# A hybrid encoder on one core: the last weight remainder of each fast step is computed later on VectorE

## The chip, the cores and the metric

The kernel runs on one core of one Trainium2 chip. The metric is the device time in microseconds (us); the kernel before takes 1527.58 us, the median of three runs from 1526.54 to 1527.63 us. The engines are TensorE (PE in the rows; PEld is its weight load), VectorE (DVE), ScalarE (ACT), GpSimd (POOL) and SyncE (SP), which issues most of the DMA loads.

## The reference

Two layers of a pre-norm encoder on 512 tokens of width 1024, in float32. Each layer mixes a latent-attention branch and a bidirectional state-space branch, and ends in a gated feed-forward block of width 2816. Only that block is touched here:

```python
def _swiglu(x, w_gate, w_up, w_down):
    return (jax.nn.silu(x @ w_gate) * (x @ w_up)) @ w_down

x = x + _swiglu(_rmsnorm(x, norm2_g[l]), w_ffn_gate[l], w_ffn_up[l], w_ffn_down[l])
```

## The kernel before, in words

**Precision.** A float32 product is made of three matmuls on a reduced type: every operand is split into a high part and a remainder ("low"), and high by high, high by low and low by high are summed in PSUM. The high part of a weight (`wh`) is a copy on ScalarE; the remainder (`wl`) is a subtraction on VectorE, source minus high part.

**Fast steps.** The first 10 of 22 column blocks of the feed-forward block in layer 0, and all 22 in layer 1, are computed by a seven-product scheme of the Strassen kind (`fast_pairs`). A step q handles one weight tile (gate for even q, up for odd q) of a block pair, against inputs that were combined once before. Its 1024x256 weights come as two slabs of 128x1024 (512 KB each). VectorE adds quarters of the slabs (`sums_first`, `sums_last` into `wsum`), and four operand tiles are split: `low(0)` straight from the first slab, `low(1)` and `low(2)` from the sums, and `corner_low` for the last quarter of the second slab, 512 columns. The products are called P1 to P7, each of 12 matmuls of 256 columns. P2 and P1 need `low(0)`, P5 and P6 `low(1)`, P3 and P7 `low(2)`, and P4 needs `corner_low`.

**Order on TensorE in step q:** P2, P1, P5 of step q, then P4 of step q-1 (`corner(q-1)`), then P6, P3, P7 of step q. P4 of q-1 also waits for `other_sums(q-1)` on VectorE, which empties its bank (the semaphore c22_done).

**Order on VectorE** is written out by hand in `fast_pairs`: `other_sums(q-1)` (lines 1803, 1806), `low(2, q)` (1723), `sums_first(q+1)` (1708, 1710), `first_sum(q)` (1798), `corner_low(q)` (1728), `low(0, q+1)` (1723), `sums_last(q+1)` (1714, 1716), `fast_scaled(q-1)` (1813 or 1816), `low(1, q+1)` (1723), and in even steps `rest(q-1)` (1821). So the slabs of step q+2 are first read in step q+1, by `sums_first(q+2)`.

**Loads.** The staging ring holds four slabs, that is two steps: two slots are in `stage`, two in `stage_more`. SyncE loads the slabs of step q+2 into the slots of step q, in order: the first slab after `sums_last(q)` and `low(0, q)`, the second one after `corner_low(q)` too (the wait on `op_lo[3]`, line 660). The queue of SyncE is strictly in order, so a slab whose slot is free still waits behind the one ahead of it.

**Parts.** The 32 steps come in four parts: 0 to 9 (layer 0), and 10 to 17, 18 to 25, 26 to 31 (layer 1), each followed by the down projection of its columns. At the last step of a part `low(0)` and `low(1)` of a next step are replaced by the remainders of two down slabs (`last_low`, line 1734), and no `sums_first` is issued, so `sums_first` for slabs that a `corner_low` of the same part has to free occurs 8, 6, 6 and 4 times, 24 in all.

Of the kernel before, what the change touches and what calls it, by code (L numbers as in the profile page):

```python
# [82 lines left out]
def first_of(h):  # L83
    return 2 * PARTS[h][0]


def last_of(h):
    return 2 * (PARTS[h][0] + PARTS[h][1]) - 1


def pair_slab(q):
    return 2 * q + (EARLY + KT * (part_of(q) - 1) if part_of(q) else 0)
# [52 lines left out]
def build(nc, xT, stream, gcols, gqk, grows, dskip, params, cmat, rope, ident_in, out):  # L145
    with ExitStack() as ctx:
# [232 lines left out]
        def fast_stage(z):  # L379
            return stage_more[:, z % 4, :] if z % 4 < 2 else stage[:, z % 4 - 2, :]  # L380
# [9 lines left out]
        def pair_slot(q, i):  # L390
            return ((LAST if layer_of(q) else S_HEAD) + i) % RING
# [1069 lines left out]
        def _(dve):  # L1461
# [241 lines left out]
            def sums_first(q):  # L1703
                a, b = fast_stage(pair_slab(q)), fast_stage(pair_slab(q) + 1)
                fast_loaded(pair_slab(q))
                fast_loaded(pair_slab(q) + 1)
                dve.drain()
                tt(wsum[:, 0, :], b[:, 0:QT], b[:, QT:2 * QT], ADD)
                dve.drain()
                tt(wsum[:, 1, :], wsum[:, 0, :], a[:, QT:2 * QT], ADD).then_inc(s12_ready, 1)  # L1710

            def sums_last(q):
                a, b = fast_stage(pair_slab(q)), fast_stage(pair_slab(q) + 1)
                tt(wsum[:, 3, :], a[:, QT:2 * QT], b[:, 0:QT], ADD)
                dve.drain()  # L1715
                tt(wsum[:, 2, :], wsum[:, 1, :], a[:, 0:QT], ADD).then_inc(s34_ready, 1)

            def low(i, q):
                s = pair_slot(q, i)
                source = (fast_stage(pair_slab(q)), wsum[:, 0:2, :].rearrange("p i c -> p (i c)"),  # L1720
                          wsum[:, 2:4, :].rearrange("p i c -> p (i c)"))[i]
                dve.wait_ge(op_hi[i], q + 1)
                tt(wl[:, s, :], source, wh[:, s, :].bitcast(F32), SUB).then_inc(op_lo[i], 1)  # L1723

            def corner_low(q):
                s = pair_slot(q, 3)
                dve.wait_ge(op_hi[3], q + 1)
                tt(wl[:, s, 0:QT], fast_stage(pair_slab(q) + 1)[:, QT:2 * QT], wh[:, s, 0:QT].bitcast(F32), SUB)\
                    .then_inc(op_lo[3], 1)

            def down_low(h, m):
                s, w = fast_slot(m), 2 * PARTS[h][1] * P
                dve.wait_ge(wh_ready, plain(h, m) + 1 - RAW)
                tt(wl[:, s, 0:w], fast_stage(down_slab(h, m))[:, 0:w], wh[:, s, 0:w].bitcast(F32), SUB).then_inc(wl_ready, 1)

            def last_low(h, m):
                if h:
                    down_low(h, m)
# [56 lines left out]
            def first_sum(q):  # L1795
                dve.wait_ge(p_copied, q + 1)
                dve.wait_ge(prod_done, DONE[q, "P2"])
                tt(tile_of(q)[:, 0, 0:HTOK], ps[:, 2 + q % 2, 0:HTOK], part_sums[:, q % 2, 0, :], SUB).then_inc(c11_done, 1)

            def other_sums(q):  # L1800
                dve.wait_ge(prod_done, DONE[q, "P3"])
                dve.wait_ge(two_copied, q + 1)
                tt(tile_of(q)[:, 0, HTOK:SEQ], part_sums[:, q % 2, 2, :], ps[:, 6 + q % 2, 0:HTOK], SUB)
                dve.wait_ge(prod_done, DONE[q, "P7"])
                dve.wait_ge(five_copied, q + 1)
                tt(tile_of(q)[:, 1, HTOK:SEQ], part_sums[:, q % 2, 1, :], ps[:, 4 + q % 2, 0:HTOK], ADD).then_inc(c22_done, 1)

            def fast_scaled(q):
                i = q // 2
                dve.wait_ge(c21_copied, q + 1)  # L1810
                dve.drain()
                if q % 2 == 0:
                    tt(act_[:, i % 2], act_[:, i % 2], RS[:, None, :].broadcast_to([P, 2, SEQ]), MUL).then_inc(gn_ready, 1)
                else:
                    dve.wait_ge(silu_ready, hid_count(i))
                    tt(up[:, i % 2], up[:, i % 2], act_[:, i % 2], MUL).then_inc(hid_ready, 1)  # L1816

            def rest(q):
                i, (high, rem) = q // 2, hid_pair(q)
                dve.wait_ge(hidh_ready, hid_count(i))  # L1820
                tt(rem, up[:, i % 2], high.bitcast(F32), SUB).then_inc(hidl_ready, 1)

            def fast_pairs(l, h):
                first, last = first_of(h), last_of(h)
                for q in range(first, last + 1):
                    if q > first:
                        other_sums(q - 1)
                    low(2, q)
                    if q < last:
                        sums_first(q + 1)  # L1830
                    first_sum(q)
                    corner_low(q)
                    if q < last:
                        low(0, q + 1)
                        sums_last(q + 1)
                    else:
                        last_low(h, 0)
                    if q == OPENS[l] + 1:
                        dve.wait_ge(rms_ready, 3 * l + 3)
                    if q > first:  # L1840
                        fast_scaled(q - 1)
                    if q < last:
                        low(1, q + 1)
                    else:
                        last_low(h, 1)
                    if q == OPENS[l]:
                        dve.wait_ge(rms_ready, 3 * l + 2)
                        dve.reciprocal(rscol[:], rscol[:]).then_inc(rs_ready, 1)
                    if q > first and q % 2 == 0:
                        rest(q - 1)  # L1850
                other_sums(last)
                last_low(h, 2)
                fast_scaled(last)
                last_low(h, 3)
                rest(last)
# [21 lines left out]
            for l in range(0, DEPTH):  # L1877
# [328 lines left out]
                fast_head(l)  # L2206
                if l + 1 < DEPTH:
                    fast_pairs(l, 0)
                    def x_rest(m):
                        dve.wait_ge(xh_ready, KT + m + 1)  # L2210
# [67 lines left out]
                else:  # L2278
                    for h in range(1, len(PARTS)):
                        fast_pairs(l, h)  # L2280
                        fast_down(h)
# [654 lines left out]
```

## Time and profile before

| | before |
|---|---|
| median of three runs | 1527.58 us |
| the profiled execution's own time | 1527.63 us |
| its span | 1525.8 us |
| PE busy | 1485.0 us (97%) |
| DVE busy | 1155.0 us (76%) |
| ACT busy | 704.4 us (46%) |
| granted TensorE clock, mean | 0.992 |

The span is the time from the first to the last record; the execution's own time is 1.8 us more. Busy shares are means over stages that are very different: the fast steps fill about 101 us of layer 0 and 220 us of layer 1. In a timeline row the columns are start, duration, engine, line, operation and what it writes and reads, and in brackets the idle time of that engine just before it with what ended it. Durations of neighbours overlap a little, so the distance between starts is what an instruction costs.

### The profile page before, as it was taken

The numbers are of one execution on the slowest core, as the hardware profiler recorded it, in microseconds if no ns is written. First come the engines' busy times: TensorE is split into PE (matmuls) and PEld (weight loads), VectorE is DVE, ScalarE is ACT, GpSimd is POOL, SyncE is SP. The second block draws the span as 40 slices with busy tenths as digits, with TensorE's granted clock in tenths as the row PEclk, the third lists the DMA queues.
The fourth block names the chain that finished last, engine by engine and source line by source line (L and its number), as shares of the span: only waits on it lengthen the run. The fifth ranks groups of instructions, "written<-read, shape, count | busy, mean of one in ns | idle before, by whom it ended". The sixth has DMA issues, their size and how long they took to land.

```text
span 1525.8 us, 24125 instructions
## 1 busy us (share of the span) xinstructions
PE 1485.0 (97%) x9324; PEld 1236.5 (81%) x9324; DVE 1155.0 (76%) x1642; ACT 704.4 (46%) x1219; POOL 313.7 (21%) x188
## 2 busy tenths in 40 slices
PE   8999999999999999999999999999999999999998
PEld 3555887778799987788878888877787998998997
DVE  5998888678899789885752972586788995796694
ACT  5463168743565621333232313587436552453351
POOL 0000053454200440000444423444541000000000
PEclk9999999999999999999999989999999999999999
DMA  7578720233233322455358632102331333233232
GB/s 252 159 232 311 254 70 1 66 102 109 69 111 98 127 97 98 168 169 165 87 169 304 207 124 84 56 1 71 110 106 61 111 123 99 83 112 125 70 107 101
DMA packets 73506, 189.59 MB, mean 124 GB/s; under 512 B 23600, under 2 KB 32176, under 8 KB 69296
## 3 DMA queue, kind: packets, MB, share of 16 engines
q1 hardware_dynamic: 41952, 145.18, 28.4%
q10 hardware_dynamic: 31440, 42.87, 9.1%
q8 instruction: 74, 1.21, 0.3%
q14 instruction: 40, 0.33, 0.1%
HBM read 155.52 MB, written 32.51 MB: 123 GB/s over the span
## 4 chain that ended last, share of the span: by engine, by line
PE 76%; DVE 12%; ACT 3%; DVEq 3%; issue 3%; POOLq 1%; POOL 1%; ACTq 0%; DMA 0%; SPq 0%
PE ps L2288 21%; PE ps L2290 20%; PE ps L2289 20%; PE ps L2431 7%; PE ps L2525 2%; PE ps L2470 1%; DVE wl L1723 1%; PE ps L2502 1%; PE ps L2301 1%; ACT prob L1375 1%; DVE up L1816 1%; ACT wh L806 1%; DVEq L1715 1%; PE ps L2516 1%; DVE nmx L2148 1%
## 5 line engine op out<-in xcount | busy, mean ns | idle before, releaser
L708 POOL TENSOR_TENSOR wl<-stage,wh 128x1024 fp32r<-128x1024 f32 x92 | 238.8, 2600 | 644.0 <-ACT wh L806 457.2
L2288 PE MATMUL ps<-XH,wh 128*128 128x256 f32 x896 | 254.4, 284 | 8.2 <-DVE wl L1723 5.1
L806 ACT ACTIVATE wh<-stage 128x1024 fp32r<-128x1024 f32 (+2 forms) x166 | 166.5, 1007 | 201.3 <-PE ps L2290 98.7
L2290 PE MATMUL ps<-XH,wl 128*128 128x256 f32 x896 | 252.4, 282 | 0.0
L2289 PE MATMUL ps<-XLr,wh 128*128 128x256 f32 x768 | 216.1, 281 | 0.0
L2288 PEld LDWEIGHTS ps<-XH,wh 128*128 128x128 f32 x896 | 169.5, 189 | 12.4 <-issue 5.6
L2290 PEld LDWEIGHTS ps<-XH,wl 128*128 128x128 f32 x896 | 169.6, 189 | 0.0
L2289 PEld LDWEIGHTS ps<-XLr,wh 128*128 128x128 f32 x768 | 145.0, 189 | 0.1
L2431 PE MATMUL ps<-X,slabs 128*128 128x512 f32 x224 | 102.5, 613 | 4.7 <-DMA X<-in_xT 4.7
L2288 PE MATMUL ps<-hid1h,wh 128*128 128x512 f32 x240 | 95.0, 396 | 0.0
L2289 PE MATMUL ps<-hid1l,wh 128*128 128x512 f32 x240 | 94.9, 396 | 0.0
L2290 PE MATMUL ps<-hid1h,wl 128*128 128x512 f32 x240 | 94.9, 395 | 0.0
L2431 PEld LDWEIGHTS ps<-X,slabs 128*128 128x128 f32 x224 | 43.0, 196 | 57.3 <-issue 51.0
L2288 PE MATMUL ps<-xgh,wh 128*128 128x512 f32 x208 | 84.6, 407 | 0.6 <-DVE xgl L1482 0.6
L2290 PE MATMUL ps<-xgh,wl 128*128 128x512 f32 x208 | 82.3, 396 | 0.0
L2289 PE MATMUL ps<-xgl,wh 128*128 128x512 f32 x208 | 82.2, 395 | 0.0
L1723 DVE TENSOR_TENSOR wl<-wsum,wh 128x1024 fp32r<-128x1024 f32 x64 | 78.1, 1221 | 3.5 <-ACT wh L806 3.4
L2288 PE MATMUL ps<-xg2h,wh 128*128 128x512 f32 x192 | 77.7, 405 | 3.1 <-DVE wl L2244 2.4
L806 ACT ACTIVATE wh<-wsum 128x1024 fp32r<-128x1024 f32 x64 | 67.4, 1054 | 23.8 <-PE ps L2290 21.2
L2289 PE MATMUL ps<-xg2l,wh 128*128 128x512 f32 x192 | 76.6, 399 | 0.0
L2290 PE MATMUL ps<-xg2h,wl 128*128 128x512 f32 x192 | 76.5, 399 | 0.0
L1863 DVE TENSOR_TENSOR scaled_down<-ps,RS 128x512 f32<-128x512 f32 x24 | 16.6, 691 | 53.4 <-PE ps L2290 53.4
(372 smaller groups left out, 3684.5 us busy)
## 6 DMA issues: line engine op xcount, KB each, us to landing
stage<-in_stream SPq DMA_DIRECT2D x166, 512.0 KB, 3.5
stage_more<-in_stream SPq DMA_DIRECT2D x46, 512.0 KB, 3.5
CPTR<-ctd_scr ACTq DMA_DIRECT2D x6, 1664.0 KB, 8.9
slabs<-in_stream SPq DMA_DIRECT2D x17, 512.0 KB, 5.2
InT<-in_scr ACTq DMA_DIRECT2D x6, 1024.0 KB, 7.9
ctd_scr<-CPp SPq DMA_DIRECT2D x4, 1152.0 KB, 7.6
in_scr<-BPI SPq DMA_DIRECT2D x4, 1024.0 KB, 4.6
ctd_scr<-CPp ACTq DMA_DIRECT2D x3, 1152.0 KB, 7.2
```

The costliest lines, as they stand in the source:

```text
L708: pool.tensor_tensor(wl[:, s, :], slab_stage(n), wh[:, s, :].bitcast(F32), ALU.subtract).then_inc(wl_ready, 1)
L806: return act.activation(o, i, ACT.Copy, **kw)
L1375: act.activation(prob[e][:], ps[:, a % 2, :], ACT.Exp, bias=nmx[:, e:e + 1], accum_out=psm[:, hp % 2, u:u + 1]).then_inc(exp_ready, 1)
L1715: dve.drain()
L1723: tt(wl[:, s, :], source, wh[:, s, :].bitcast(F32), SUB).then_inc(op_lo[i], 1)
L1816: tt(up[:, i % 2], up[:, i % 2], act_[:, i % 2], MUL).then_inc(hid_ready, 1)
L1863: tt(scaled_down[:, m % 2, :], ps[:, m % 2, :], RS[:], MUL).then_inc(down_read, 1)
L2288: pe.matmul(o, wt[0], x[0], start=start, stop=False, skip_group_check=onto)
L2289: pe.matmul(o, wt[0], x[1], start=False, stop=False, skip_group_check=onto)
L2290: return pe.matmul(o, wt[1], x[0], start=False, stop=stop, skip_group_check=onto)
L2431: return pe.matmul(o, raw_slab(n)[:, k * P:(k + 1) * P], X[:, k, :], start=start, stop=stop)
L2525: last = pe.matmul(ps[:, 6 + gi, q * NCH:(q + 1) * NCH], CP[h, r, 2 * q + d, at:at + P], S[h, r, 2 * q + d, :], start=False, stop=(d == 1 ...
```

## The change

The call `corner_low(q)` moves, within the same step, from behind `first_sum(q)` to behind `low(1, q+1)` (or `last_low(h, 1)` in the last step of a part). Its semaphore waits and increments are the same.

```diff
                     first_sum(q)
-                    corner_low(q)
                     if q < last:
                         low(0, q + 1)
                         sums_last(q + 1)
...
                         low(1, q + 1)
                     else:
                         last_low(h, 1)
+                    corner_low(q)
                     if q == OPENS[l]:
                         dve.wait_ge(rms_ready, 3 * l + 2)
```

The function it calls is unchanged:

```python
            def corner_low(q):
                s = pair_slot(q, 3)
                dve.wait_ge(op_hi[3], q + 1)
                tt(wl[:, s, 0:QT], fast_stage(pair_slab(q) + 1)[:, QT:2 * QT], wh[:, s, 0:QT].bitcast(F32), SUB)\
                    .then_inc(op_lo[3], 1)
```

On VectorE an even step inside a part (first part) reads as follows before the change; 1728 is `corner_low(q)`, the rows of 1723 are `low(0, q+1)` and `low(1, q+1)`:

```order
L1708 TENSOR_TENSOR wsum<-stage 128x512
L1710 TENSOR_TENSOR wsum<-wsum,stage 128x512
L1798 TENSOR_TENSOR act<-ps,part_sums 128x256
L1728 TENSOR_TENSOR wl<-stage_more,wh 128x512
L1723 TENSOR_TENSOR wl<-stage,wh 128x1024
L1714 TENSOR_TENSOR wsum<-stage 128x512
L1716 TENSOR_TENSOR wsum<-wsum,stage 128x512
L1816 TENSOR_TENSOR up<-up,act 128x1024
L1723 TENSOR_TENSOR wl<-wsum,wh 128x1024
L1821 TENSOR_TENSOR hid1l<-up,hid1h 128x1024
```

And so after it:

```order
L1798 TENSOR_TENSOR act<-ps,part_sums 128x256
L1723 TENSOR_TENSOR wl<-stage,wh 128x1024
L1714 TENSOR_TENSOR wsum<-stage 128x512
L1716 TENSOR_TENSOR wsum<-wsum,stage 128x512
L1816 TENSOR_TENSOR up<-up,act 128x1024
L1723 TENSOR_TENSOR wl<-wsum,wh 128x1024
L1728 TENSOR_TENSOR wl<-stage_more,wh 128x512
L1821 TENSOR_TENSOR hid1l<-up,hid1h 128x1024
L1803 TENSOR_TENSOR act<-part_sums,ps 128x256
L1806 TENSOR_TENSOR act<-part_sums,ps 128x256
L1723 TENSOR_TENSOR wl<-wsum,wh 128x1024
L1708 TENSOR_TENSOR wsum<-stage_more 128x512
```

Five instructions that stood behind `corner_low` now stand ahead of it; behind it, up to the next `sums_first` (the last row), four are left. In an odd step there is no 1821, and three are left (first part again):

```order
 L1813 TENSOR_TENSOR act<-act,RS 128x1024
 L1723 TENSOR_TENSOR wl<-wsum,wh 128x1024
+L1728 TENSOR_TENSOR wl<-stage,wh 128x512
 L1803 TENSOR_TENSOR up<-part_sums,ps 128x256
 L1806 TENSOR_TENSOR up<-part_sums,ps 128x256
```

The order of instructions on TensorE, ScalarE, GpSimd and SyncE is the same in both kernels.

## Rows read from the trace of the kernel before

**Rows 1.** The page, busy time of TensorE over the span
```profile
PE 1485.0 (97%) x9324; PEld 1236.5 (81%) x9324; DVE 1155.0 (76%) x1642; ACT 704.4 (46%) x1219; POOL 313.7 (21%) x188
```

**Rows 2.** Stretch, us, busy PE, PEld, DVE, ACT, POOL, clock, DMA: three pairs, part 0
```profile
438.00:499.00 61.00, 60.58 (x509) 60.06 (x508) 57.77 (x76) 34.55 (x56) 0.00 (x0) 1.00 0.32 104
```

**Rows 3.** Timeline of TensorE where P4 of an even step begins
```profile
448.39 0.28 PE L2290 MATMUL ps<-XH,wl 128*128 128x256 f32 x1
448.81 0.36 PE L2288 MATMUL ps<-XH,wh 128*128 128x256 f32 x1
449.01 0.28 PE L2289 MATMUL ps<-XLr,wh 128*128 128x256 f32 x1
449.13 0.28 PE L2290 MATMUL ps<-XH,wl 128*128 128x256 f32 x1
```

**Rows 4.** Timeline of VectorE, an even step and the beginning of the next two
```profile
441.12 0.69 DVE L1728 TENSOR_TENSOR wl<-stage_more,wh 128x512 fp32r<-128x512 f32 x1 [0.23 <-ACT wh L806]
...
448.25 0.42 DVE L1806 TENSOR_TENSOR act<-part_sums,ps 128x256 f32<-128x256 f32 x1
...
449.89 0.69 DVE L1708 TENSOR_TENSOR wsum<-stage_more 128x512 f32<-128x512 f32 x1
...
467.03 1.23 DVE L1821 TENSOR_TENSOR hid1l<-up,hid1h 128x1024 fp32r<-128x1024 f32 x1
...
470.14 0.69 DVE L1708 TENSOR_TENSOR wsum<-stage_more 128x512 f32<-128x512 f32 x1
```

**Rows 5.** Timeline of VectorE, the odd step between them
```profile
451.60 0.68 DVE L1728 TENSOR_TENSOR wl<-stage,wh 128x512 fp32r<-128x512 f32 x1
452.20 1.22 DVE L1723 TENSOR_TENSOR wl<-stage_more,wh 128x1024 fp32r<-128x1024 f32 x1
...
457.16 0.42 DVE L1803 TENSOR_TENSOR up<-part_sums,ps 128x256 f32<-128x256 f32 x1
...
458.19 1.23 DVE L1723 TENSOR_TENSOR wl<-wsum,wh 128x1024 fp32r<-128x1024 f32 x1 [0.28 <-ACT wh L806]
459.51 0.69 DVE L1708 TENSOR_TENSOR wsum<-stage 128x512 f32<-128x512 f32 x1
```

**Rows 6.** Waits of SyncE's queue (total, times, longest), and one issue
```profile
SPq L660 <- DVE wl L1728: 264.1, 32, 18.4
```
```profile
441.90 0.33 SPq L654 DMA_DIRECT2D stage_more<-in_stream  x1
```

**Rows 7.** Time to landing: into stage_more; then those issued at 353.18 and 353.55
```profile
DMA to landing us min/median/max: 3.3/3.5/7.6
```
```profile
stage<-in_stream SPq DMA_DIRECT2D x1, 512.0 KB, 3.8
...
stage_more<-in_stream SPq DMA_DIRECT2D x1, 512.0 KB, 4.7
```

**Rows 8.** Timeline of VectorE, the first three steps of three parts
```profile
425.26 0.17 DVE L1848 RECIPROCAL rscol<-rscol 128x4 f32<-128x4 f32 x1
...
439.10 0.69 DVE L1708 TENSOR_TENSOR wsum<-stage 128x512 f32<-128x512 f32 x1
```
```profile
1185.33 0.17 DVE L1848 RECIPROCAL rscol<-rscol 128x4 f32<-128x4 f32 x1
...
1198.49 0.69 DVE L1708 TENSOR_TENSOR wsum<-stage 128x512 f32<-128x512 f32 x1
```
```profile
1306.73 0.70 DVE L1728 TENSOR_TENSOR wl<-stage_more,wh 128x512 fp32r<-128x512 f32 x1 [0.71 <-ACT wh L806]
...
1310.98 0.42 DVE L1803 TENSOR_TENSOR act<-part_sums,ps 128x256 f32<-128x256 f32 x1
...
1324.58 0.69 DVE L1708 TENSOR_TENSOR wsum<-stage 128x512 f32<-128x512 f32 x1
```

**Rows 9.** Timeline of VectorE, behind the last step of the last part
```profile
1492.34 1.23 DVE L1821 TENSOR_TENSOR hid1l<-up,hid1h 128x1024 fp32r<-128x1024 f32 x1 [0.26 <-ACT hid1h L806]
1495.32 0.69 DVE L1863 TENSOR_TENSOR scaled_down<-ps,RS 128x512 f32<-128x512 f32 x1 [1.76 <-PE ps L2290]
```

## The prediction

> **What bounds the kernel now.** I read the page first, then the busy time by stretch, then the timelines of TensorE and VectorE side by side, then the waits of SyncE's queue. TensorE is busy 97% of the span [rows 1], so anything that makes it wait is paid in full. In the steps that the change touches it is busy 60.58 of 61.00 us, and VectorE 57.77 of them [rows 2]: the reader is to see that both engines are full there, VectorE nearly as much as TensorE. A pair of steps lasts 470.14 - 449.89 = 20.25 us, from one `sums_first` to the one two steps later [rows 4].
>
> Who leads shows at the start of P4 of an even step. TensorE starts a matmul each 0.12 us, as at 449.01 and 449.13, but here it goes from 448.39 to 448.81 and on to 449.01: 0.30 + 0.08 = 0.38 us lost [rows 3]. It resumes 0.14 us after the end of line 1806 on VectorE (448.25 + 0.42 = 448.67), which is `other_sums` of the same step, whose semaphore P4 needs [rows 4]. There are 12 such gaps in the four parts, of which one stands here. So at that point VectorE is late, and each us added to it in a step arrives at TensorE undiminished. VectorE itself idles only 0.23 us ahead of `corner_low` in even steps [rows 4] and 0.28 us ahead of `low(2)` after odd ones [rows 5]; its own work in a pair is 20.25 - 0.28 - 0.23 = 19.74 us, TensorE's 20.25 - 0.38 = 19.87 us.
>
> **The change, part by part.** No instruction is added or removed; 32 instances of one subtraction move back.
>
> *What it gives.* In even steps `corner_low` no longer stands waiting for ScalarE's copy: 0.23 us. `fast_scaled` and the activation behind it come 0.60 us earlier (the pitch of the moved instruction, 452.20 - 451.60 [rows 5]), so the copy that `low(2)` waited for is earlier, and its 0.28 us go. Together 0.51 us a pair on VectorE, more than the gap on TensorE. If nothing else changed, the 12 gaps would go: 12 x 0.38 = 4.6 us.
>
> *What it costs.* P4 does not wait for the later remainder: `corner_low(q)` still stands ahead of `other_sums(q)`, for which P4 waits anyway. The one who does is SyncE. All 32 loads of a second slab are released by line 1728 [rows 6], in the trace 0.09 us after its end (441.12 + 0.69 = 441.81, issue at 441.90 [rows 4, 6]). That slab belongs to step q+2, and VectorE reads it in `sums_first(q+2)`, still in step q+1. Now it lands around 441.90 + 3.5 = 445.4 and is read at 449.89, 4.5 us of cover. After the change:
>
> - The instruction starts 7.27 - 0.60 = 6.67 us behind `sums_first`: an odd step takes 457.16 - 449.89 = 7.27 us from there to line 1803 [rows 4, 5], all of which now precedes it but its own pitch. In an even step the same work precedes it.
> - It ends 0.69 us later, the load is issued 0.09 us after that, and lands L later. The median is 3.5 us and the least 3.3 [rows 7]. SyncE then issues the next slab right behind it, as its slot has been free for a while. The nearest case in the trace is the load at 353.18, followed by two others within a us: 3.8 us [rows 7]. I take L = 3.65, between the two, with 3.4 and 3.9 as ends.
> - From landing to the start of line 1708 I take 0.1 us, like the 0.09 of SyncE; bounds 0 and 0.2.
>
> So a `sums_first` can follow the one before no sooner than 6.67 + 0.69 + 0.09 + 3.65 + 0.1 = 11.2 us. What lies beside the load on VectorE is too short: from the end of `corner_low` to `sums_first` it has 470.14 - 467.03 - 0.09 = 3.02 us of work in an even step [rows 4] and 459.51 - 457.16 - 0.28 - 0.09 = 1.98 us in an odd one [rows 4, 5], against 0.09 + 3.65 + 0.1 = 3.84. It idles 0.8 and 1.9 us. The pair becomes 2 x 11.2 = 22.4 us, which is 2.15 more than 20.25. TensorE needs 19.87 and follows.
>
> On the slab behind another in one ring: DMA: Bandwidth & Descriptors, HWDGE ordering, in the Trainium skill, says that each DMA engine consumes descriptors in ring order; by this the slab behind should not slow the one in front and L would be 3.5, the sum 24 x 0.15 = 3.6 us less. The row at 353.18 says 3.8. The same page, Anatomy of one DMA, has a fit for the other issue path of about 2.0 us plus the bytes over 436 GB/s, which as an estimate from the page is 3.2 us for 512 KB, and the sum would be 24 x 0.45 = 10.8 us less; the trace's own median of 3.5 speaks against it.
>
> *The sum, by parts.* In the first step of a part there is some slack, so I place the first `corner_low` by the rows. Part 0: it now ends where the reciprocal stood, less 0.60, plus 0.69: 425.26 + 0.09 = 425.35; `sums_first` follows at + 3.84 = 429.2 and the next at + 11.2 = 440.4, against 439.10 before: 1.3 us late [rows 8]. Part 1 in the same way: 1185.33 + 0.09 + 3.84 + 11.2 = 1200.5 against 1198.49: 2.0 [rows 8]. Part 2: in its first step the idle 0.71 us also go: 1310.98 - 0.71 + 0.09 + 3.84 + 11.2 = 1325.4 against 1324.58: 0.8 to 0.9 [rows 8]; part 3 begins with the same pattern: 0.9. That is 5.1 us for two waits in each part, 8 of the 24. The 16 others come in 3 + 2 + 2 + 1 = 8 further pairs: 8 x 2.15 = 17.2. Off go the 0.23 us of idle time in the last even step of each part: 4 x 0.23 = 0.9. The last step of a part also frees its slot later, here for the fourth down slab, whose copy on ScalarE stands ahead of the copy of the hidden columns. In the last part VectorE's remainder of these ends at 1493.57, and the sum that needs them is read at 1495.32, so there is little cover [rows 9]; that may cost 0 to 1 us, I take 0.5. Sum: 5.1 + 17.2 - 0.9 + 0.5 = 21.9 us. The saving of 4.6 us is not to be added: the gaps that it would close are wider now, and the part of it that VectorE keeps is in the 11.2. Against the profiled execution's own 1527.63 us, 0.05 above the median of the runs, this makes 1549.5 us.
>
> **Rivals.**
>
> *Hidden after all, faster.* If the load were back before VectorE asks, only the gain is left: 1527.6 - 4.6 = 1523 us. For it: the 19.74 against 19.87 us. Against it: this needs a landing within 3.02 - 0.19 = 2.8 us in even and 1.8 us in odd steps, and the shortest landing recorded is 3.3 [rows 7]. The point from which it decides is L = 1.8; up to 2.8 only the odd steps wait. Chance 0.03.
>
> *Waits and gains cancel.* If a wait in an early step were swallowed by slack that I don't see (TensorE running ahead on VectorE), only a few pairs would carry it, and with the gain the time would be 1525 to 1531. Against it: the gaps at P4 recur in every pair, so there is no slack to swallow it. Chance 0.03.
>
> *The two slabs share the DMA engines, clearly slower.* If their data interleave, the first lands when the pair does. The load issued 0.37 us behind the one at 353.18 took 4.7 us [rows 7], so it landed 5.07 us after the first was issued. With L = 5.07 a turn is 1.42 us longer, 24 x 1.42 = 34 us more, 1584; with a third of it, 1561. For it: a load into `stage_more` took as much as 7.6 [rows 7]. Against it: the first of the three took 3.8. Chance 0.07 for over 1559.
>
> *The change does not do what it says.* The order rows show the move in every step and no other engine's order altered, so I give it no chance of its own.
>
> **How the numbers follow.** The forecast has 0.87. Its own range: L from 3.4 to 3.9 and the release from 0 to 0.2 move a turn by -0.35 to +0.35, times 24 that is 8.4 us either way: 1541 to 1558. That holds most of its chance; I reach to 1559 for the sharing of engines and leave out the rest. Of no change this kernel can tell about 0.2%, 3 us. Slower by more: 0.87 + 0.07 = 0.94 and a bit of the cancelling case; within: 0.03; faster: 0.03.
>
> **What would show it.** VectorE waiting ahead of line 1708 for the DMA into `stage` or `stage_more`, 24 times, in turn about 0.8 us after even and 1.9 us after odd steps; `sums_first` each 11.2 us; no idle time of VectorE ahead of 1728 inside the parts; the second slab issued right after line 1728 and the next slab right behind it; TensorE's gap ahead of P4 grown, and a new one ahead of P5, as `low(1)` comes late; the rest of the program as before. No wait at 1708 would break the forecast; waits of the same number with another length would mean that L was mis-sized.

## The result: slower, and by the mechanism of the forecast

| | before | after |
|---|---|---|
| median | 1527.06 us (4 runs) | 1551.79 us (1546.35 to 1552.27, 4 runs) |
| profiled execution's own time | 1527.63 us | 1550.33 us |
| its span | 1525.8 us | 1548.5 us |

The ratio is 1.0156, with a 95% interval of 1.0132 to 1.018. The forecast was 1549.5 us with a range of 1541 to 1559.

The page of the changed kernel: busy time over the span, then the chain that ended last by engine. The first answers to [rows 1].

```profile
PE 1491.1 (96%) x9324; PEld 1238.2 (80%) x9324; DVE 1155.0 (75%) x1642; ACT 707.2 (46%) x1219; POOL 311.8 (20%) x188
...
PE 59%; DVE 21%; DMA 6%; DVEq 5%; issue 4%; ACT 3%; ACTq 1%; POOLq 1%; POOL 1%; SPq 0%
```

The chain of the kernel before:

```profile
PE 76%; DVE 12%; ACT 3%; DVEq 3%; issue 3%; POOLq 1%; POOL 1%; ACTq 0%; DMA 0%; SPq 0%
```

VectorE does the same 1155.0 us of work. The transfers, which had 0% of the chain before (and VectorE 12%), now have 6% of it, and VectorE has 21%. The busy time of the same stretch as in [rows 2], with the same columns:

```profile
438.00:499.00 61.00, 56.04 (x454) 54.12 (x454) 49.93 (x67) 31.45 (x50) 0.00 (x0) 1.00 0.30 104
```

TensorE has 454 matmuls in these 61 us where it had 509, at the same granted clock. So the loss is time without work, and not slower work. The waits of VectorE, and the wait of SyncE's queue that answers to [rows 6] (total in us, times, longest):

```profile
DVE wsum L1708 <- DMA stage<-in_stream: 25.2, 12, 2.4
DVE wsum L1708 <- DMA stage_more<-in_stream: 16.2, 12, 2.3
SPq L660 <- DVE wl L1728: 353.8, 32, 21.4
```

There are 24 waits ahead of `sums_first`, 41.4 us in all. In the kernel before there is none of them, while VectorE waited for ScalarE's copies ahead of 1728 and of 1723:

```profile
DVE wl L1728 <- ACT wh L806: 14.9, 14, 2.1
...
DVE wl L1723 <- ACT wh L806: 3.4, 12, 0.3
```

Both entries are gone from the list of the changed kernel. 41.4 - 18.3 = 23.1 us, against a span that grew by 22.7; smaller entries moved too (ahead of 1734 from 0.9 to 3.8 us).

One turn, on VectorE's timeline, first behind an even step, then behind an odd one:

```profile
440.73 0.69 DVE L1708 TENSOR_TENSOR wsum<-stage 128x512 f32<-128x512 f32 x1 [2.09 <-DMA stage<-in_stream]
...
447.39 0.68 DVE L1728 TENSOR_TENSOR wl<-stage_more,wh 128x512 fp32r<-128x512 f32 x1
447.99 1.22 DVE L1821 TENSOR_TENSOR hid1l<-up,hid1h 128x1024 fp32r<-128x1024 f32 x1
...
452.00 0.69 DVE L1708 TENSOR_TENSOR wsum<-stage_more 128x512 f32<-128x512 f32 x1 [0.99 <-DMA stage_more<-in_stream]
...
459.03 0.69 DVE L1728 TENSOR_TENSOR wl<-stage,wh 128x512 fp32r<-128x512 f32 x1
...
463.76 0.69 DVE L1708 TENSOR_TENSOR wsum<-stage 128x512 f32<-128x512 f32 x1 [2.24 <-DMA stage<-in_stream]
...
475.13 0.69 DVE L1708 TENSOR_TENSOR wsum<-stage_more 128x512 f32<-128x512 f32 x1 [1.08 <-DMA stage_more<-in_stream]
```

From 440.73 to the start of 1728 are 6.66 us (6.67 forecast). It ends at 448.07. SyncE issues the load 0.09 us later and the next slab right behind it; the two lines below it give their times to landing:

```profile
448.16 0.33 SPq L654 DMA_DIRECT2D stage_more<-in_stream  x1
448.58 0.38 SPq L654 DMA_DIRECT2D stage<-in_stream  x1
...
stage_more<-in_stream SPq DMA_DIRECT2D x1, 512.0 KB, 3.7
stage<-in_stream SPq DMA_DIRECT2D x1, 512.0 KB, 4.6
```

448.16 + 3.7 = 451.86, and `sums_first` starts at 452.00. The turns (from one `sums_first` to the next) are 11.27, 11.76 and 11.37 us here, and 11.05 to 11.54 us elsewhere from the third step of a part on. The 11.76 holds a stall of 0.44 us ahead of line 1716, put down to issue, which appears once in this profile.

TensorE waits where the forecast put it. Its timeline, the first matmuls of a product, with the idle time before them:

```profile
447.53 0.39 PE L2288 MATMUL ps<-XH,wh 128*128 128x256 f32 x1 [0.20 <-DVE wl L1723]
450.02 0.36 PE L2288 MATMUL ps<-XH,wh 128*128 128x256 f32 x1 [0.81 <-DVE act L1806]
...
470.57 0.38 PE L2288 MATMUL ps<-XH,wh 128*128 128x256 f32 x1 [0.73 <-DVE wl L1723]
```

The one at 450.02 is P4 of an even step, which lost 0.38 us in the kernel before [rows 3]; it now waits 0.81 us. Those at 447.53 and 470.57 are P5, which waits for `low(1)` and did not wait before.

By parts, from the first `sums_first` (1708) to `other_sums` (1806) of the last step but one:

| part | before | after | more | forecast |
|---|---|---|---|---|
| 0 | 89.70 us | 98.04 us | 8.34 | 7.5 |
| 1 | 68.77 | 74.67 | 5.90 | 6.1 |
| 2 | 69.99 | 75.07 | 5.08 | 5.0 |
| 3 | 49.76 | 53.00 | 3.24 | 2.8 |
| sum | 278.22 | 300.78 | 22.56 | 21.4 |

The forecast of a part is its lateness at the third step, plus 2.15 us for each further pair, less 0.23. The four stretches grow by nearly as much as the span (22.7 us), but outside them there are further differences, which cancel. The last step of part 0, from one 1806 to the next, takes 8.40 us instead of 6.51, and the stretches behind the parts are shorter by 0.5, 0.6, 0.6 and 0.1 us.

The 1.9 us go with a meeting of VectorE and GpSimd. The first two lines are of the changed kernel, the last two of the one before:

```profile
517.62 2.38 POOL L708 TENSOR_TENSOR wl<-stage_more,wh 128x1024 fp32r<-128x1024 f32 x1 [122.64 <-ACT wh L806]
517.74 3.35 DVE L1723 TENSOR_TENSOR wl<-wsum,wh 128x1024 fp32r<-128x1024 f32 x1
...
509.34 1.22 DVE L1723 TENSOR_TENSOR wl<-wsum,wh 128x1024 fp32r<-128x1024 f32 x1
509.75 3.08 POOL L708 TENSOR_TENSOR wl<-stage_more,wh 128x1024 fp32r<-128x1024 f32 x1 [114.81 <-ACT wh L806]
```

`low(2)` starts 0.12 us behind GpSimd's subtraction and takes 3.35 us instead of 1.22; `corner_low`, at 522.66 behind another one at 522.49, takes 2.90 us (1.17 before). split_load, below, shows the same two (3.36 and 2.89 us, last step 8.41 us). No run isolates it.

### The profile page after: what moved, and what is told of

The parts are those of the page before. It is cut to its first block, busy times and chain, and to the rows that moved or that the text cites. A ratio compares the mean times of both kernels' runs of the same rounds, so it can differ in the third digit from the quotient of the medians.

```text
span 1548.5 us, 24125 instructions
## 1 busy us (share of the span) xinstructions
PE 1491.1 (96%) x9324; PEld 1238.2 (80%) x9324; DVE 1155.0 (75%) x1642; ACT 707.2 (46%) x1219; POOL 311.8 (20%) x188
## 4 chain that ended last, share of the span: by engine, by line
PE 59%; DVE 21%; DMA 6%; DVEq 5%; issue 4%; ACT 3%; ACTq 1%; POOLq 1%; POOL 1%; SPq 0%
PE ps L2288 15%; PE ps L2290 15%; PE ps L2289 15%; PE ps L2431 6%; DVE wl L1723 4%; DMA stage_more<-in_stream 3%; DMA stage<-in_stream 3%; PE ps L2525 2%; PE ps L2470 1%; DVEq L1715 1%; DVE wsum L1708 1%; DVE wsum L1716 1%; PE ps L2502 1%; DVE wsum L1714 1%; DVE wl L1728 1%
## 5 line engine op out<-in xcount | busy, mean ns | idle before, releaser
L2288 PE MATMUL ps<-XH,wh 128*128 128x256 f32 x896 | 257.8, 288 | 23.2 <-DVE wl L1723 12.2
L1921 DVE TENSOR_TENSOR gates<-ps,RS 128x512 f32<-128x512 f32 x32 | 21.9, 690 | 45.7 <-PE ps L2290 41.5
```

The source lines that it names most:

```text
L1921: tt(gates[:, g, :], ps[:, gate_bank(l, g), :], RS[:], MUL).then_inc(gate_free, 1)
L2288: pe.matmul(o, wt[0], x[0], start=start, stop=False, skip_group_check=onto)
```

## The experiments

Two theories are weighed. **L**: the price is the load of the second slab, which `corner_low` releases. **O**: the price is the new order of VectorE's and ScalarE's work itself. Each kernel was timed beside 29 or 30 runs of the kernel before, of 1523.0 to 1531.8 us, medians 1526.88 in the first group, 1527.66 in the second and 1528.13 in the third.

### late_release: the old order, the late load

```diff
                 if i:
                     sp.wait_ge(op_lo[3], q + 1)
+                    if q < last_of(part_of(q)):
+                        sp.wait_ge(op_lo[1], q + 2)
```

> The order on VectorE is that of the kernel before; only SyncE's wait for the second slab of a step is later: it also waits for low(1) of the next step, so the load goes out about where it does in the changed kernel. Theory L (the late load is the cost): the turn is 7.35 + 0.09 + 3.7 + 0.2 = 11.3 us, VectorE waits ahead of sums_first as in the changed kernel, time 1546 to 1553 us. Rival O (the order of work on VectorE and ScalarE is the cost): the order is the old one, so 1526 to 1529 us and no wait ahead of sums_first of over 0.5 us.

Measured: 1552.59 us (1551.02 to 1554.27), ratio 1.0164, interval 1.0143 to 1.0185. The waits of VectorE (lines are shifted by two: 1710 is the first sum, 1730 `corner_low`):

```profile
DVE wsum L1710 <- DMA stage<-in_stream: 20.9, 12, 1.8
DVE wsum L1710 <- DMA stage_more<-in_stream: 15.7, 12, 2.2
DVE wl L1730 <- ACT wh L808: 7.3, 8, 1.3
```

The old order with a late load costs what the change costs. O is refuted: its time was 1526 to 1529 us.

### own_quarter: the new order, the load not tied to it

```diff
-                if i:
-                    sp.wait_ge(op_lo[3], q + 1)
...
+            def corner_quarter(q):
+                sp.dma_start(crn[:, q % 2, :], stream[LAST + pair_slab(q) + 1, :, QT:2 * QT])\
+                    .then_inc(crn_loaded[q % 2], 16)
...
+            def next_quarter(q, stop):
+                if q + 2 < stop:
+                    sp.wait_ge(op_lo[3], q + 1)
+                    corner_quarter(q + 2)
...
-                tt(wl[:, s, 0:QT], fast_stage(pair_slab(q) + 1)[:, QT:2 * QT], wh[:, s, 0:QT].bitcast(F32), SUB)\
+                tt(wl[:, s, 0:QT], crn[:, q % 2, :], wh[:, s, 0:QT].bitcast(F32), SUB)\
```

> The order on VectorE is that of the changed kernel, but the quarter of a slab that corner_low and its copy on ScalarE read comes by a further load of 256 KB into a buffer of its own, so that the second slab's slot is free after sums_last and low(0), as the first one's. Theory L: no wait ahead of sums_first, the gaps of TensorE ahead of P4 close, 12 x 0.38 = 4.6 us less than the kernel before, 1522 to 1525 us. Rival O: the late remainder costs what it costs in the changed kernel, 1545 to 1552 us. Rival G (the gain is not there, as TensorE is held by something else once VectorE is early): 1526 to 1529 us.

Measured: 1524.37 us (1517.45 to 1526.87, 12 runs), ratio 0.9974, interval 0.9959 to 0.9989. The order of the changed kernel is faster than the old one once the load of the second slab does not hang on it. The busy time of the same stretch:

```profile
438.00:499.00 61.00, 61.00 (x518) 61.00 (x517) 58.48 (x78) 37.14 (x56) 0.00 (x0) 1.00 0.39 134
```

518 matmuls and no idle time of TensorE, though the transfers moved 134 GB/s instead of 104. The forecast's 4.6 us for the closed gaps lie within the interval, which is 1.7 to 6.3 us.

### behind_sums and behind_scaled: earlier places

`corner_low(q)` behind `sums_last(q+1)`, ahead of `fast_scaled(q-1)`:

```diff
                     first_sum(q)
-                    corner_low(q)
...
                     else:
                         last_low(h, 0)
+                    corner_low(q)
                     if q == OPENS[l] + 1:
```

> corner_low moves only behind sums_last, ahead of fast_scaled. Theory L: from its end to the next sums_first VectorE has 3.02 + 2.28 = 5.3 us of work in even and 1.98 + 2.28 = 4.26 in odd steps, against about 4.0 that the load takes with its two releases: no wait. The idle 0.23 us ahead of corner_low goes, the 0.28 ahead of low(2) stays, so a pair takes 20.0 us for 20.25: 12 x 0.23 = 2.8 us less than before, 1524 to 1526 us. Rival O: the later the worse, half of the loss of the changed kernel, 1535 to 1541 us.

Measured: 1523.48 us (1518.47 to 1525.61), 0.5 us under the range I gave, ratio 0.9969, interval 0.9956 to 0.9982. Run again beside other runs of the kernel before:

> The same kernel as behind_sums, again, beside other runs of the kernel before. If its gain is real (theory L: the idle 0.23 us ahead of corner_low goes and the load is covered), a ratio of 0.997 to 0.999; if it was the spread of the runs, 0.999 to 1.001.

Measured: 1523.87 us, ratio 0.9974, interval 0.9961 to 0.9988. The gain is real, and this later place is no worse than the old one, where O wanted half the loss. Its waits for transfers ahead of 1708, in the second profile:

```profile
DVE wsum L1708 <- DMA stage_more<-in_stream: 2.6, 4, 0.9
DVE wsum L1708 <- DMA stage<-in_stream: 0.8, 2, 0.5
```

Six are left of 24, four of them into `stage_more`, once in each part.

One place later, behind `fast_scaled`, ahead of `low(1)`:

```diff
                         fast_scaled(q - 1)
+                    corner_low(q)
                     if q < last:
                         low(1, q + 1)
```

> corner_low moves behind fast_scaled, ahead of low(1). Theory L: cover is 3.02 + 1.14 = 4.16 us in even steps and 1.98 + 1.14 = 3.12 in odd ones, against about 4.0: about 0.9 us of wait in each odd step and none in even ones, the two idle times of VectorE (0.23 and 0.28) go, so a pair takes 19.74 + 0.9 = 20.6 us, 0.4 more than before: 8 pairs and the beginnings of the parts, 1528 to 1534 us. Rival O: two thirds of the loss, 1540 to 1546 us.

Measured: 1525.34 us (1520.12 to 1528.36), ratio 0.9981, interval 0.9965 to 0.9996. Two odd steps and the even one between, on VectorE's timeline:

```profile
460.23 0.69 DVE L1708 TENSOR_TENSOR wsum<-stage 128x512 f32<-128x512 f32 x1 [1.00 <-DMA stage<-in_stream]
470.61 0.69 DVE L1708 TENSOR_TENSOR wsum<-stage_more 128x512 f32<-128x512 f32 x1
480.61 0.69 DVE L1708 TENSOR_TENSOR wsum<-stage 128x512 f32<-128x512 f32 x1 [0.86 <-DMA stage<-in_stream]
490.99 0.69 DVE L1708 TENSOR_TENSOR wsum<-stage_more 128x512 f32<-128x512 f32 x1
```

The waits came as L said, about 0.9 us behind odd steps and none behind even ones. But the pair takes 20.38 us (470.61 to 490.99) and not 20.6, and the time was under the range I gave. My 19.74 us for VectorE's own work in a pair was too much: with a wait of 0.86 in 20.38 it is 19.5. I had also taken off an idle time that lies outside the pair: the 0.23 us at 441.12 stand ahead of 449.89, where it begins. What the pair does hold is short waits that are not marked as idle: its 1728 starts 0.50 us behind the start of 1798 (460.88 and 461.38), where the odd step has 0.33 (451.27 and 451.60).

### only_even, only_odd, only_last: the change in some steps

```diff
-                    corner_low(q)
+                    if not (q % 2 == 0):
+                        corner_low(q)
...
+                    if q % 2 == 0:
+                        corner_low(q)
```

The other two have `q % 2 == 1 and q < last` and `q == last` as their condition.

> corner_low at its late place in even steps alone, in odd ones at its old one. Theory L: waits of about 1.0 us ahead of sums_first behind even steps, in the 12 - 4 = 8 of them that are not the first of a part, where an idle time of about 2 us stood anyway; a pair is 19.74 + 1.0 + about 0.2 = 20.9 to 21.0 us for 20.25: 8 x 0.7 = 5.6 us more than before, 1530 to 1536 us. Rival O: half of the loss, 1537 to 1541 us.

Measured: 1529.18 us (1524.78 to 1532.15), ratio 1.0011, interval 0.9997 to 1.0024: 1.5 us more than the kernel before, and just under the range I gave.

> corner_low at its late place in odd steps alone (the last step of a part left as it was). Theory L: waits of about 2.1 us ahead of sums_first behind odd steps, a pair is 19.74 + 0.2 + 2.1 = 22.0 us for 20.25; 8 pairs at 1.75 and up to 1 us at the beginning of each part: 1540 to 1546 us. Rival O: half of the loss, 1537 to 1541 us.

Measured: 1540.55 us (1536.74 to 1542.91), ratio 1.0088, interval 1.007 to 1.0107: 12.9 us more. The waits ahead of 1708 of only_even, then of only_odd:

```profile
DVE wsum L1708 <- DMA stage_more<-in_stream: 14.1, 12, 1.8
```

```profile
DVE wsum L1708 <- DMA stage<-in_stream: 22.2, 12, 2.3
```

Twelve waits each, of the same kind and nearly the same size as in the changed kernel (16.2 and 25.2 us), but the losses are very unequal. That is L's arithmetic of cover: an odd step has no `rest` (1821) to put between the release and the read. O wanted equal halves of 1537 to 1541 us; the time of only_odd fits both theories, that of only_even only L. The two losses sum to 14.4 us, and the full change costs 24.7. I read this so, without a run that shows it alone: a pair of the kernel before has 20.25 - 19.5, about 0.7 us, in which VectorE waits anyway. Late remainders use this time up, once in each of the three kernels, so the sum of the two halves takes it off twice; for 12 pairs that is 8 us as an estimate. Both profiles still show 8 waits of 7.9 and 8.1 us for ScalarE ahead of 1728, and only_even the 12 of 3.4 us ahead of 1723. With both late, these entries are gone.

> corner_low at its late place in the last step of each part alone. The prediction put 0.5 us on this (0 to 1), by the fourth down slab that lands later. Theory L with that term: 1527 to 1528 us; a kernel that cannot be told from the one before. If the copy on ScalarE held up the hidden columns in all four parts, 1529 to 1531 us.

Measured: 1523.81 us (1522.60 to 1530.86), ratio 0.9985, interval 0.9973 to 0.9998. That was not expected, and the profile doesn't show it: its four stretches of fast steps sum to 279.39 us, against 278.22 before. So it was run again:

> The same kernel as only_last, again. Its profile showed no shorter stretch of fast steps than the kernel before, so if the 0.9985 was the spread of the runs elsewhere in the program, the ratio is now within 0.999 to 1.001; if the late place at the end of a part saves something, again 0.998 to 0.999.

Measured: 1525.30 us (1522.22 to 1529.58), ratio 0.9989, interval 0.9975 to 1.0003, stretches 279.33 us. A loss of more than 0.5 us at the ends of the parts is ruled out.

The two profiles of this one kernel have spans of 1521.1 and 1525.2 us, and the difference lies between parts 0 and 1, where the change does nothing: from the last 1806 of part 0 to the first 1708 of part 1 are 612.0 and 617.2 us. The granted clock of TensorE (the last column but two) shows where, only_last first:

```profile
880.00:890.00 10.00, 10.00 (x147) 9.06 (x148) 6.31 (x10) 2.70 (x4) 2.40 (x1) 1.00 0.53 195
880.00:890.00 10.00, 10.00 (x134) 9.58 (x133) 3.25 (x7) 2.70 (x4) 1.04 (x1) 0.66 0.37 128
```

In the 5 us before these, TensorE is busy 4.18 us in only_last and 3.85 in only_last_2. The kernel before has 0.51 in these 10 us, and 617.2 us in the stretch. The profiles of own_quarter, behind_sums and behind_scaled show 1.00 and 611.9 to 612.6 us, but the second profile of behind_sums 0.51 and 618.7 us. So this stretch alone can be 5 to 7 us longer in one execution of a kernel than in another, more than the gains that are weighed here. Without it, that is from the first 1708 within the steps of part 0 to the last 1806 of that part, and from the first 1708 within the steps of part 1 to the end, only_last takes 442.5 us in both profiles, and the kernel before 442.7. A saving in the parts is thus not seen; why the first group gave 0.9985 stays open.

### split_load: a smaller load behind the same order

```diff
                 if i:
+                    z = pair_slab(q) + i + 4
+                    sp.dma_start(fast_stage(z)[:, 0:QT], stream[LAST + z, :, 0:QT]).then_inc(half_loaded[z % 4 // 2], 16)
                     sp.wait_ge(op_lo[3], q + 1)
+                    sp.dma_start(fast_stage(z)[:, QT:2 * QT], stream[LAST + z, :, QT:2 * QT])\
+                        .then_inc(fast_staged[z % 4], 16)
```

> The changed kernel, but the second slab is loaded in two halves: the first 256 KB as soon as the sums of its predecessor are done, the other 256 KB, which corner_low reads, behind corner_low. Theory L: the price of a turn is the time to landing of what is released by corner_low. Loads of 256 KB into a buffer took 3.0 us in the kernel with the quarter of its own, for about 3.7 for 512 KB, so a turn is 6.67 + 0.69 + 0.09 + 3.1 + 0.2 = 10.75 us for 11.3, 24 x 0.6 = 14 us less than the changed kernel: 1533 to 1541 us. Rival O (the order of work is the cost): as the changed kernel, 1547 to 1553 us.

Measured: 1526.12 us (1520.57 to 1530.78), ratio 0.9992, interval 0.9976 to 1.0008: no longer slower than the kernel before, with the whole order of the changed kernel. The direction is L's, the size was missed by 7 to 15 us. One of its second halves, by time to landing, and VectorE's reads of the slabs (1724 is the first sum here):

```profile
stage_more<-in_stream SPq DMA_DIRECT2D x1, 256.0 KB, 2.6
```

```profile
449.09 0.69 DVE L1724 TENSOR_TENSOR wsum<-stage_more 128x512 f32<-128x512 f32 x1
459.58 0.69 DVE L1724 TENSOR_TENSOR wsum<-stage 128x512 f32<-128x512 f32 x1 [0.98 <-DMA stage<-in_stream]
469.96 0.69 DVE L1724 TENSOR_TENSOR wsum<-stage_more 128x512 f32<-128x512 f32 x1
```

I had taken 3.1 us for a load of 256 KB from a kernel in which it had others ahead of it; it lands in 2.6. With 0.09 + 2.6 + 0.14 = 2.8 us even steps, whose cover is 3.0, don't wait at all, and odd ones wait 1.0 instead of 2.2. A turn is then no longer set by the load alone, and 24 x 0.6 was the wrong sum. All 32 second halves landed in 2.5 to 3.0 us.

### mixed and own_behind_sums: faster than both

The latest place with cover in each kind of step:

```diff
                         last_low(h, 0)
+                    if q % 2:
+                        corner_low(q)
...
                         fast_scaled(q - 1)
+                    if q % 2 == 0:
+                        corner_low(q)
```

> corner_low behind fast_scaled in even steps and behind sums_last in odd ones: the latest of the places tried at which the load has cover (4.16 and 4.26 us against about 4.0). Theory L: as behind_sums, ratio 0.996 to 0.999, no wait of over 0.3 us ahead of sums_first beyond the first two steps of a part. If the cover of 4.16 us is not enough, as landing took up to 3.8 us, waits of 0.1 to 0.3 us in even steps, ratio 0.998 to 1.000.

Measured: 1521.24 us (1517.54 to 1523.43, 7 runs), ratio 0.9962, interval 0.9946 to 0.9977. The same stretch, which again has no idle time of TensorE:

```profile
438.00:499.00 61.00, 61.00 (x518) 61.00 (x517) 57.69 (x77) 36.94 (x56) 0.00 (x0) 1.00 0.29 105
```

behind_sums with the buffer of own_quarter:

> corner_low behind sums_last and its quarter in a buffer of its own. Theory L: nothing waits for the load in either kernel; what it adds to behind_sums is that TensorE's last gaps and the waits at the beginnings of parts go, 0 to 3 us less: 1521 to 1525 us, ratio 0.996 to 0.998. Rival: the 256 KB more in each step cost bandwidth, ratio over 1.000.

Measured: 1522.81 us (1517.05 to 1525.99), ratio 0.997, interval 0.9956 to 0.9984. The intervals of these two, own_quarter and behind_sums overlap, so which of them is the best is not settled. mixed needs no buffer and no further load; it would be my choice.

The profiles agree with the ratios when the stretch between parts 0 and 1, with its two levels of the clock, is left out. Against the 442.7 us of the kernel before, the rest takes:

| kernel | profile, without that stretch | by ratio of the runs |
|---|---|---|
| late_release | +24.7 us | +25.0 us |
| the change | +23.1 | +23.8 |
| only_odd | +12.5 | +13.4 |
| only_even | +3.6 | +1.7 |
| split_load | -0.8 | -1.2 |
| behind_scaled | -3.2 | -2.9 |
| behind_sums, twice | -4.7, -4.8 | -4.7, -4.0 |
| mixed | -4.9 | -5.8 |
| own_quarter | -5.6 | -4.0 |
| own_behind_sums | -5.6 | -4.6 |

## Why the prediction was right, and where it missed

- *Who leads.* VectorE sets the pace at P4 of even steps, with a loss of 0.38 us each: shown by the kernels in which VectorE is earlier (own_quarter, mixed), where these gaps are gone and TensorE is busy for 61.00 of 61.00 us. They are 4.0 and 5.8 us faster by ratio (5.6 and 4.9 by the table above), around the 4.6 forecast.
- *The release.* SyncE issues 0.09 us behind 1728, and the read at 1708 then waits, 24 times: as forecast. That the load and not the order is the cause is shown by late_release (1.0164 with the old order) and own_quarter (0.9974 with the new one).
- *The turn.* Forecast 11.2 us, measured 11.05 to 11.54, once 11.76. The term L was 3.65; the 32 loads that 1728 releases landed in 3.5 to 4.0 us, with a median of 3.64. The last 0.1 from landing to start was 0.14. By the trace even steps wait 0.8 to 1.1 us (0.8 forecast; 1.9 to 2.3 behind the first step of a part), odd ones 1.9 to 2.4 (1.9 forecast).
- *The slab behind.* The trace shows a median of 3.64 us for the first slab with the next one issued 0.4 us behind it, against 3.5 with the next one 2.45 us behind (the kernel before), and 4.3 to 4.8 us for that next one, once 5.7. The Trainium skill (DMA: Bandwidth & Descriptors, HWDGE ordering) states that on each DMA engine descriptors are consumed in ring order, from which the prediction worked out a first slab that is not slowed at all: the price was not quite nothing, about 0.15 us.
- *VectorE's own work in a pair.* Forecast 19.74 us, by behind_scaled 19.5; this reading was wrong, in that it took off an idle time of the pair before. It did not matter to the sum, as a turn that is set by the load does not contain it, but it made me too pessimistic of behind_scaled and only_even.
- *The last step of a part.* I gave 0.5 us for the fourth down slab. ScalarE does wait 0.52 us for it, at 1513.10. But from the last `other_sums` of the part's last even step to the first down sum are 1518.02 - 1502.85 = 15.17 us, before it was 1495.32 - 1480.06 = 15.26: nothing was lost, and behind parts 1 and 2 the change even gains 0.6 us each. This term was mis-sized, within the bounds given for it (0 to 1). The last step of part 0 does take 1.9 us more, but not by a down slab, as it has none: this loss, which goes with GpSimd's subtractions, is not in the prediction at all.
- *The sum.* By its terms: the first two waits of the parts 5.1 forecast and 5.9 measured (1.6, 2.1, 1.0 and 1.2 us), the further pairs 17.2 and 17.7, the idle time off at the end of the parts 0.9 and 1.0. Together 21.9 us were forecast with the term of the last step; the span grew by 22.7 and the stretches by 22.6, and the medians of the runs lie 24.7 us apart.
- *Rivals.* "Hidden after all" is what behind_sums and own_quarter show when the condition is met; here it was not, since no load that 1728 released landed under 3.4 us. "Sharing of engines" turned out as about 0.15 us on the first slab, not 1.4. "Waits and gains cancel" did not happen in the full change; in split_load waits and gains did come out about even.

## What to carry to other kernels

An instruction that is late for nobody who reads its result may still be the last reader of a buffer: before moving it, look for the load that it releases, and count the work between that release and the first read of what is loaded, in each variant of the loop. Here that was 3.0 and 2.0 us against about 3.9, and the release at the right place (5.3 and 4.3 us in behind_sums, 4.2 and 4.3 in mixed) gave a gain instead of a loss. Where the cover can't be had, a smaller last piece of the load, or a copy of the shared piece in a buffer of its own, cuts the tie.

## What the runs showed of the hardware

A load of 512 KB lands 3.5 us after issue (median, kernel before), and the 256 KB of split_load in 2.6. Halving the size saves 0.9 us, so by these two sizes about 1.7 us would not depend on it, half of the 3.5; that is an estimate, with no third size to test it. With a slab issued 0.4 us behind, the first 512 KB land in 3.5 to 4.0 us and the second in 4.3 to 4.8, once 5.7.

A two-input subtraction on VectorE that starts 0.1 to 0.2 us behind one on GpSimd (2.4 to 2.5 us) takes 3.35 us instead of 1.22, or 2.90 instead of 0.69. The changed kernel and split_load show this once each for both lengths; no run tests what holds it up.

Executions of the same kernel differ by up to 8 us (1523.4 to 1531.8 for the kernel before in the first group), more than the gains of 3 to 6 us that are read from their means. In the profiles 5 to 7 us of that lie in one place, where TensorE is granted 1.00 of its clock in some executions (2.4 GHz) and 0.51 in others (near 1.2 GHz), also of one kernel (behind_sums, and in part only_last with 1.00 and 0.66). The stretches of fast steps are far steadier (only_last: 279.39 and 279.33 us).
